# Order of the attention score matmuls and the form of the probability transposes in a two-block kernel

## What was changed

The score loop now goes through the four heads one after the other, with a head's key blocks inside it; before, it went through the two pairs of heads and, in each, through the key blocks with the two heads of the pair alternating. The same matmuls write the same places. The probability transposes are issued as ordinary matmuls with the identity as the moving operand instead of as the transpose form of the matmul.

```diff
@@ d_scores
-                for half in range(2):
+                for j, h in enumerate(HEAD_AT):
+                    rows = slice(DH * (h % 2), DH * (h % 2) + DH)
+                    q = perm(pt2[rows, Q2 + 2 * g + h // 2, :], g, b)
+                    k = pt2[rows, K2 + 2 * g + h // 2, :]
                     for c, kb in enumerate(d_blocks(n)):
-                        for j in (half, half + 2):
-                            h = HEAD_AT[j]
-                            rows = slice(DH * (h % 2), DH * (h % 2) + DH)
-                            q = perm(pt2[rows, Q2 + 2 * g + h // 2, :], g, b)
-                            k = pt2[rows, K2 + 2 * g + h // 2, :]
-                            lo = j * 256 + c * P
-                            mm = pe.matmul(bank2(2 * (n % 2))[:, lo:lo + P], q, perm(k, g, kb),
-                                           start=True, stop=True)
+                        lo = j * 256 + c * P
+                        mm = pe.matmul(bank2(2 * (n % 2))[:, lo:lo + P], q, perm(k, g, kb),
+                                       start=True, stop=True)
                 mm.then_inc(sem("d_scored"), 1)
@@ d_turned
-                        mm = pe.transpose(bank2(4)[:, lo:lo + P], pr2[n % 2][:, j, c * P:(c + 1) * P], ident)
+                        mm = pe.matmul(bank2(4)[:, lo:lo + P], pr2[n % 2][:, j, c * P:(c + 1) * P], ident, start=True, stop=True)
```

## The computation

```python
def dilated_window_attention(q, k, v, window, dilation):
    # q, k, v: (B, S, H, HEAD_DIM), HEAD_DIM = 64
    span = window // dilation
    chunk = dilation * BLOCK                    # BLOCK = 128
    ...
    nb = s_pad // chunk
    qb, kb, vb = (a.reshape(B, nb, BLOCK, dilation, H, hd) for a in (q, k, v))
    kk, vv = with_prev(kb), with_prev(vb)       # the previous block and the current one
    scores = jnp.einsum('bnirhd,bnjrhd->bnrhij', qb, kk)
    ...
    scores = jnp.where(valid[None, :, None, None], scores, -jnp.inf)
    m = jnp.max(scores, axis=-1, keepdims=True)
    p = jnp.exp(scores - m)
    den = jnp.sum(p, axis=-1)
    o = jnp.einsum('bnrhij,bnjrhd->bnirhd', p, vv)
    ...
    return o, lse

for g, (window, dilation) in enumerate(((128, 1), (512, 4), (2048, 16))):
    o, l = dilated_window_attention(q[:, :, sl], k[:, :, sl], v[:, :, sl], window, dilation)
    ...
alpha = jax.nn.softmax(jnp.stack(lses, axis=0), axis=0)
attn = jnp.sum(alpha[..., None] * jnp.stack(outs, axis=0), axis=0)
```

## Baseline

| | before |
|---|---|
| median of three runs | 2807.67 us (2804.58 to 2816.74) |
| the profiled execution's own time | 2807.67 us |
| its span in the trace | 2805.9 us |
| TensorE busy, whole span | 2612.4 us (93%) |
| TensorE weight loads busy | 2110.5 us (75%) |
| VectorE busy | 1286.7 us (46%) |
| ScalarE busy | 642.1 us (23%) |
| score matmuls of the stage (L2130), 1838 to 1934 us | 280 entries, 35.1 us |
| transposes of the stage (L2144), same stretch | 140 entries, 22.2 us |
| value matmuls of the stage (L2155), same stretch | 280 entries, 37.3 us |

### Its profile

One profiled execution on the slowest core, in us unless ns is written; L12 is line 12 of the kernel. 1 busy time (PEld: TensorE's weight loads), 2 busy tenths in 40 slices (PEclk: granted clock), 3 DMA queues, 4 the chain that ended last, 5 costly groups with the idle time before them and its releaser, 6 DMA issues.

```text
span 2805.9 us, 33365 instructions
## 1 busy us (share of the span) xinstructions
PE 2612.4 (93%) x12447; PEld 2110.5 (75%) x12447; DVE 1286.7 (46%) x1809; ACT 642.1 (23%) x1014; POOL 808.5 (29%) x450
## 2 busy tenths in 40 slices
PE   6997999999989999999999799997689999999996
PEld 4886657777768878787787688886578888888885
DVE  4787124344335353535345645565553333333336
ACT  4110224444223101010101321064341110110102
POOL 1235221100123323242424334301533333333331
PEclk9998999999989999999999899998899999999998
DMA  6621300000231313131313122102321111111112
GB/s 254 214 85 44 105 1 14 15 1 1 68 90 53 105 52 105 52 105 53 104 62 103 30 105 56 47 24 81 105 90 46 52 45 52 53 53 52 47 48 108
DMA packets 202036, 194.98 MB, mean 69 GB/s; under 512 B 19361, under 2 KB 180257, under 8 KB 201377
## 3 DMA queue, kind: packets, MB, share of 16 engines
q1 hardware_dynamic: 199824, 187.05, 20.8%
q10 hardware_dynamic: 2128, 6.82, 0.9%
HBM read 176.45 MB, written 16.81 MB: 69 GB/s over the span
## 4 chain that ended last, share of the span: by engine, by line
PE 77%; DVE 7%; POOL 5%; DMA 5%; issue 4%; ACT 2%; SPq 0%; ACTq 0%; POOLq 0%; DVEq 0%
PE ps_all L443 36%; PE ps_all L479 19%; PE ps_all L1964 4%; PE ps_all L1954 3%; DMA b_w_raw<-mlp_w 3%; PE ps_all L1977 3%; DVE b_ada_acc L1497 2%; PE ps_all L460 2%; POOL b_dn_h L423 1%; POOL b_up_h L408 1%; PE ps_all L2155 1%; PE ps_all L2130 1%; POOL b_dn_l L426 1%; DMA b_xtok<-x 1%; PE ps_all L2144 1%
## 5 line engine op out<-in xcount | busy, mean ns | idle before, releaser
L443 PE MATMUL ps_all<-b_hn_h,b_up_h 128*128 128x512 f32 (+1 forms) x1760 | 533.5, 387 | 20.8 <-POOL b_up_l L411 20.8
L443 PE MATMUL ps_all<-b_hn_l,b_up_h 128*128 128x512 f32 (+1 forms) x1760 | 531.2, 386 | 0.0
L443 PE MATMUL ps_all<-b_hn_h,b_up_l 128*128 128x512 f32 (+1 forms) x1760 | 530.9, 386 | 0.0
L408 POOL TENSOR_SCALAR b_up_h<-b_w_raw 128x1024 fp32r<-128x1024 f32 (+1 forms) x130 | 175.1, 1347 | 1127.6 <-PE ps_all L443 856.1
L443 PEld LDWEIGHTS ps_all<-b_hn_h,b_up_h 128*128 128x128 f32 x1760 | 325.9, 188 | 88.9 <-issue 21.2
L443 PEld LDWEIGHTS ps_all<-b_hn_h,b_up_l 128*128 128x128 f32 x1760 | 326.6, 188 | 67.1
L443 PEld LDWEIGHTS ps_all<-b_hn_l,b_up_h 128*128 128x128 f32 x1760 | 326.5, 188 | 67.1
L479 PE MATMUL ps_all<-b_hid_h,b_dn_h 128*128 128x512 f32 x800 | 315.4, 394 | 22.6 <-DVE b_xt L1517 20.0
L411 POOL TENSOR_TENSOR b_up_l<-b_w_raw,b_up_h 128x1024 fp32r<-128x1024 f32 (+1 forms) x130 | 315.7, 2428 | 10.8
L479 PE MATMUL ps_all<-b_hid_l,b_dn_h 128*128 128x512 f32 x800 | 311.7, 390 | 0.0
L479 PE MATMUL ps_all<-b_hid_h,b_dn_l 128*128 128x512 f32 x800 | 311.4, 389 | 0.0
(11 more groups left out here) (306 smaller groups left out, 3304.1 us busy)
## 6 DMA issues: line engine op xcount, KB each, us to landing
b_w_raw<-mlp_w SPq DMA_DIRECT2D x64, 512.0 KB, 5.0
b_ada_in<-w_ada SPq DMA_DIRECT2D x16, 1536.0 KB, 7.0
b_w_raw<-w_up SPq DMA_DIRECT2D x44, 512.0 KB, 3.8
b_w_raw<-w_in SPq DMA_DIRECT2D x38, 512.0 KB, 3.9
b_ada_in<-ada_w SPq DMA_DIRECT2D x8, 2048.0 KB, 8.1
b_w_raw<-w_down SPq DMA_DIRECT2D x22, 512.0 KB, 3.4
xt_spill<-b_xt SPq DMA_DIRECT2D x2, 4096.0 KB, 13.0
b_xt<-xt_spill SPq DMA_DIRECT2D x2, 4096.0 KB, 12.4
```

The costliest lines, as they stand in the source:

```text
L408: pool.tensor_scalar(up_h[:, slot, 0:n], w_raw[:, slot, 0:n], 0.0, 1.0, ALU.add, ALU.mult).then_inc(raw_split, 1)
L443: mm = pe.matmul(dst, w[:, slot, k * P:(k + 1) * P], x[:, k, c:c + width], start=(k == 0 and n == 0), stop=(k == kt - 1 and n == 2))
```

## Forecast, written ahead of the run

The prediction took TensorE to bound the attention stage: 20 us for transposes (17 plus about 3 at half clock) and 19 us for scores make 39 us, less 2 for shrinking waits, giving 2845 us, between 2826 and 2858.

## On the chip

Change in run time: +0.74%.

| | before | after |
|---|---|---|
| median | 2806.99 us (2803.19 to 2816.74, 6 runs) | 2826.63 us (2819.58 to 2838.69, 6 runs) |
| ratio | | 1.0074 (1.0053 to 1.0094) |
| span in the trace | 2805.9 us | 2820.7 us |
| first score matmul to the first instruction that weighs the groups (L1665) | 101 us | 119 us |

What follows compares the result with a forecast made beforehand.

Steps and rivals of the forecast that it cites:

- the 17 us of the transposes: Attention stage: 140 probability transposes, each costing 251 instead of 128 ns as a plain f32 matmul, add 17 us.
- the 3 us of half clock: Transposes in the attention stage: about 3 us more where a pass runs at half clock, making 20 us.
- the 19 us of the scores: Score matmuls of the attention steps: contiguous 6 us less 1 us hidden, plus strided 14 us, from lost pairing.
- TensorE bounds the stage: The 24 attention steps, about 95 us: TensorE matmuls hold 81% of the chain, so its changes reach the end almost whole.
- The 2 us taken off for waits that shrink: Attention stage: 2 us subtracted from the summed 39 us because waits shrink.
- A transpose is one pass, an f32 matmul with the identity two: Probability transposes: one pass of 128 to 148 ns each before, two passes and 251 ns a matmul after.
- Two score passes on different halves run together: Old score order, contiguous operands: 68 ns a pass, about half of a lone pass's 119 ns, since two run together.
- The new order makes neighbours share a half, so the pairing is lost: New score loop: neighbours mostly share a half, so contiguous passes take about 119 ns, 120 x 50 ns = 6 us.
- Strided operands make each pass slow by itself: Strided scores: a lone pass costs about 220 ns against 136 to 156, 160 x 85 ns = 14 us; the favoured case.
- a shared path: Strided scores, the case not favoured: paired passes only share one slow path, so losing the pairing costs nothing.
- The strongest way to the other side: Attention stage: second passes hide under weight loads, same-half scores overlap; about 2806 us; same 0.05, faster 0.03.

## Review

### Why the prediction was right on direction and bound and too large in size

The forecast was 2845 us, 38 us above before, in a range from 2826 to 2858 us; the median came out at 2826.63 us, about 20 us above before, at the lower edge. That it lies inside by 0.63 us is luck, as single executions of the changed kernel ran from 2819.58 to 2838.69 us. Term by term, the 17 us of the transposes, the 3 us of half clock and the 19 us of the scores were 15.3, -3.5 and 6.7 us in the first pair of profiles.

The main cause of the loss, counted at full clock, is the second pass of the transposes: 15.3 us of the attention stage, against 6.7 us for the order of the scores. Changed alone, the transposes took the kernel from 2806.84 to 2818.87 us (ratio 1.0042, 1.0027 to 1.0057). Eight of them took 1.98 us instead of 1.03 in the chain that sets the end, and four took 1.09 instead of 0.59. The second cause is that part of the score passes no longer run in pairs: 0.55 us more in each step of 256 keys whose tokens lie side by side (contiguous), 1.12 us in each that takes every fourth token (strided), nothing in the steps of 128 keys. Changed alone, the order took the kernel to 2821.66 us (ratio 1.0056, 1.0040 to 1.0071), more than its passes cost, since more of the program then ran at half clock. The two parts account for the stage: 94.5 us before at full clock, 15.3 and 6.7 make 116.5 us, and the two profiled stages of the changed kernel, less the 2.9 and 6.9 us that half clock cost them, took 116.4 and 116.5 us.

**TensorE bounds the stage: right.** It held 81% of the chain before and 85% after, and the growth of busy time less the idle time that went away (18.5 us) is the growth of the stage (18.4 us). The 2 us taken off for waits that shrink were right too: that idle time fell by 2.5 us.

**A transpose is one pass, an f32 matmul with the identity two, 128 against 251 ns: right.** After, 16 passes in 1.98 us are 248 ns a matmul. The estimate of 17 us at full clock was close: with the transposes alone the stage took 109.8 us with no half clock, and the stage before, less its half clock, comes to 94.5 us (100.9 us less the 6.4 us by which its pieces between 1850 and 1864 us exceed their length at full clock); the difference is 15.3 us.

**3 us more where passes run at half clock: wrong.** It took the half clock to stay where it was, on contiguous steps from 1850 us on. In the profiled executions of the changed kernel it fell on 10 and 20 us of the stage, against 16 and 23 us before, and partly on strided score steps, which take 3.30 us at either clock. In the first pair of profiles this gave back 3.5 us: 6.4 us before against 2.9 us after.

**Two score passes on different halves run together: right.** The Trainium skill, "TensorEngine Tiling (Array Packing)", section "Key Properties", says that different tiles can execute weight loads and matmuls in parallel; the trace agrees, with 16 contiguous passes in 1.09 us, where one pass alone holds a slot of 0.11 us.

**The new order makes neighbours share a half, so the pairing is lost, 19 us: the step that failed, in size.** The scores cost 7 us in passes: 4 x 0.55 + 4 x 1.12 = 6.7 us, the first three contiguous steps of 256 keys being hidden behind ScalarE and VectorE. The forecast had assumed that only passes next to each other pair up. By the start times, TensorE started a pass of the other half ahead of up to three earlier passes of the first half. A 128-key step has runs of four passes on one half, so it lost nothing (1.24 us against 1.23), where the forecast had counted about 85 ns for each of its passes. That term was also mis-added: by the forecast's own figures a pass of these steps goes from 156 to 220 ns, 64 ns more, which makes 11.5 us for the strided scores and not 14. A 256-key step has runs of eight and lost four slots of its sixteen passes, not eight. With the heads reordered so that runs were four long, 256-key steps came back to 1.19 and 2.36 us (1.09 and 2.18 before) and the kernel to a ratio of 1.0009 (0.9989 to 1.0030). The Trainium skill, "TensorE: Matmul & The Clock Gate", section "The mechanism", says that weight loads for another row group are pulled ahead of matmuls in flight, and that matmuls themselves stay in program order; in this trace the matmul pass of the other half starts ahead as well, with three earlier ones waiting, and the measurement decides.

**Strided operands make each pass slow by itself, so a lone one costs as much as a pair: right.** Lone strided passes started 0.235 us apart, and a pair took (2.18 - 1.23)/4 = 0.24 us; the forecast had 0.22 us. Two readings stood against each other there, a slow pass or a shared path; had the pair shared one path, the lone passes would have been faster.

**The strongest way to the other side, that second passes hide and nothing changes: did not come.** Every second pass of a transpose showed in the chain at 0.12 us.

**What the parts cost alone: mostly half clock.** The two parts timed one by one cost 12 and 15 us, together 20. Each execution has its mean granted clock on record, and 2 x (1 - clock) x span is its time at half clock. On average that was 197 us of the whole program before (29 executions), 184 us with the transposes alone (12), 222 us with the order alone (12), 198 us with the heads alternating (10) and 195 us after (12). In the profiled stages 10 us at half clock cost 3 to 4 us. So, by estimate, the transposes alone gained 4 to 5 us, which leaves 10 to 11 us of 15.3 (12 measured), and the order alone lost 8 to 10 us more, which makes 14 to 17 us (15 measured). The extra half clock goes with the runs of eight passes on one half: with the heads alternating, which is all that sets that kernel apart from the order alone, it was gone.

**Left open.** Where the clock falls is known in part, why it falls is not. In all four profiles with runs of eight passes on one half it fell in the strided 256-key steps, with TensorE busy throughout, and in none of the four others. Early in the stage it fell in some executions and not in others: in the kernel before from 1850 us, after TensorE had been busy for only 6.2 of the 11 us from 1839 on, but with the heads alternating it stayed full after a similar start (6.2 of 11 us).

### What to carry to other kernels

Count passes, not instructions: an f32 transpose in the transpose form was one pass and the matmul with the identity two, and in a stage where TensorE holds the chain each pass of 128 contiguous columns showed as 0.12 us. For 64-row matmuls on alternate halves of the array, what matters is how many passes in a row go to the same half: runs of four kept nearly all pairs, runs of eight lost half of them. Give the granted clock a term of its own that the change may move, read from more than one profile, since where it falls moved the same stage by 3 to 8 us between two executions of one kernel.

### What the runs showed of the hardware that was not expected

- A score pass for one half of the array started while three earlier passes of the other half were still waiting (two passes started at 1877.3 us, in a step whose order has four passes of one half first).
- Strided score passes that run on one half take 3.30 us for 16 at granted clock 1.0 and also at 0.50; contiguous ones took 1.64 us at full clock and 3.02 us at half clock.
- The same kernel had 16 us at half clock in the stage in one execution and 23 us in another; the new order alone had 33 and 57 us.
- In the changed kernel the granted clock fell to 0.50 during strided 256-key steps, half of whose score passes ran alone, although TensorE had been busy for 48.00 of 48.00 us from 1850 to 1898 us; in the kernels whose strided passes ran in pairs it stayed at 1.00 there.
